# Two last units of a matrix product, taken by tokens, with the output of the first 128 tokens ahead

## The chip, the cores and the metric

One core of a Trainium2 chip runs the kernel. The metric is the device time of one execution in microseconds (us), as the median over several runs; a lower time is better. TensorE (PE) does the matrix products into PSUM banks, VectorE (DVE) and ScalarE (ACT) read PSUM and work elementwise, SyncE (SP) issues the transfers.

## What is computed

The reference is one inference step of a decoder layer for 272 prompt tokens (16 of them meta tokens) and 64 tokens of running sequences. Only its end matters here:

```python
x = x + merged @ w_o
u = jax.nn.relu(rmsnorm(x, g_ffn) @ w_up)
x = x + (u * u) @ w_down
...
y_prompt = rmsnorm(xp, g_final)[:, N_META:]
y_sample = rmsnorm(xs, g_final)
```

So the last product (with `w_down`, 8192 x 2048) gives the final x, whose rows are divided by the root of their mean square, multiplied by `g_final` and stored: 256 prompt rows and 64 sample rows of 2048 numbers in float32.

## The kernel before

The state is kept transposed: `xT` holds x as 16 blocks of 128 channels, each with 320 token columns (prompt tokens 0 to 255, then the 64 samples). A product streams the weights through a ring of four slots (`RING`). A **unit** is one slot: 4 x 128 rows by 256 columns of a weight matrix, 512 KB. ACT writes its high part (L648), DVE the rest (L1006), and TensorE multiplies high by high, high by low and low by high (`blocks`, L1549): 2 column blocks x 3 products x 4 row blocks = 24 matmuls of 128x128 weights by 320 token columns. Four units (2048 rows) make one of the groups that fill an accumulator pair: `ACC[0]` is PSUM banks 0 and 1, `ACC[1]` banks 2 and 3, taken in turn. DVE adds an accumulator to `xT` (L1512), ACT squares the new x into `tmp` (L954) and multiplies x by `g_final` (L958), and DVE sums the squares in `sqacc` (L1516).

The order on every engine is written by hand, and engines wait for each other by semaphores. The tail runs as follows.

- `last_group` (L1891) does the last two groups. Of the last one, `ACC[1]`, units 0 to 2 go as usual; unit 3 goes one column block after the other, each with its own signal (`s_lastb`).
- DVE adds each of the two blocks to `xT` (L1504), ACT squares each (L975), and DVE adds the first one's squares to `sqacc` (L1509), the second goes to TensorE directly.
- TensorE sums the squares over channels by three one-column matmuls with `sqacc` as weights (L1926) and three with `tmp` (L1931) into `M[0]`, which is PSUM bank 4. These are float32, and each counts as two in the profile.
- DVE makes mean and epsilon (L1534), ACT the root (L977), DVE the reciprocal (L1536) and one Newton step of four instructions (`root_step`, L1011), for all three token tiles at once: tile 0 is tokens 0 to 127, tile 1 tokens 128 to 255, tile 2 the 64 samples.
- TensorE transposes `xT` back into token rows (`by_tokens`, L1887): a part is one tile by 512 channels, four transposes into one bank. The 12 parts go in the order of `YPARTS` (L265) through seven banks (`YBANK`).
- DVE (parts 0, 2, ...; L1543) and ACT (parts 1, 3, ...; L987) multiply a part by the root's column into `yo`, and SP stores it (L519): 256 KB for tiles 0 and 1, 128 KB for tile 2.

Of the kernel before, what the change touches and what calls it, by code (L numbers as in the profile page):

```python
# [27 lines left out]
ALU = mybir.AluOpType  # L28
ACT = mybir.ActivationFunctionType
P = 128  # L30
# [7 lines left out]
UK = 4  # L38
# [5 lines left out]
def build(nc, x_prompt, x_sample, state_C, state_n, state_m, state_conv, meta, g_mix, w_in, b_in,  # L44
# [77 lines left out]
    with ExitStack() as ctx:  # L122
# [255 lines left out]
        s_ul = sem("u_low_ready")  # L378
        s_x2 = sem("x2_ready")
        s_x2q = sem("x2_sq_ready")  # L380
        s_x2b = sem("x2_last_block_ready")
# [6 lines left out]
        s_y = sem("y_ready")  # L388
        s_yout = sem("y_stored")
        s_lastb = sem("last_blocks_done")  # L390
        s_gx = sem("x2_times_g_ready")
        s_yodd = sem("y_odd_ready")


        def cut(w):
# [15 lines left out]
        def _(sp):  # L411
# [213 lines left out]
        def _(act):  # L625
# [344 lines left out]
            act.wait_ge(s_tab, 1)  # L970
            a.activation(spart[:, 0], ssum[:], ACT.Sqrt).then_inc(s_tab, 1)
            act.wait_ge(s_ac2, NMG)
            for b in range(GB):
                act.wait_ge(s_x2b, b + 1)
                a.activation(tmp[:, b, 0:TO], xT[:, KB - GB + b, :], ACT.Square).then_inc(s_x2q, 1)  # L975
            act.wait_ge(s_r3, 1)
            a.activation(rcol[:], ssum[:], ACT.Sqrt).then_inc(s_r3a, 1)  # L977
            act.wait_ge(s_x2q, NMG + 1)
            act.wait_ge(s_gx, KB - 1)
            a.activation(xT[:, KB - 1, :], xT[:, KB - 1, :], ACT.Copy, scale=vecT[:, VL + KB - 1:VL + KB]) \  # L980
             .then_inc(s_gx, 1)
            act.wait_ge(s_r3, 6)
            for i, (n, q) in enumerate(YPARTS):
                if i % 2 == 1:
                    nt = P if n < 2 else TS
                    act.wait_ge(s_yt, i + 1)
                    a.activation(yo[0:nt, n, 512 * q:512 * q + 512], ps[0:nt, YBANK[i % len(YBANK)], :], ACT.Copy,  # L987
                                 scale=rcol[0:nt, n:n + 1]).then_inc(s_yodd, 1)

        @block.vector  # L990
        def _(dve):
# [467 lines left out]
            def ffn(c, first=False, last=False):  # L1459
# [25 lines left out]
                def down(jj, tail):  # L1485
                    for pair in range(2):
                        base = U_FF + UCH * c + 4 * NMG + 8 * jj
                        for p in range(NU):
                            if not (tail and pair == 1 and p + LEAD >= NU):
                                split(base, 4 * pair + p + LEAD)  # L1490
                        j = 2 * jj + pair
                        if tail and pair == 1:
                            dve.wait_ge(s_ac2, NMG)
                            v.tensor_tensor(sqacc[:, 0, :], sqacc[:, 0, :], sqacc[:, 1, :], ALU.add).then_inc(s_ac2, 1)
                        if not (tail and pair == 1):
                            dve.wait_ge(unit_used, RING + base + 4 * pair + 4)

                        dve.wait_ge(evacuated, 2 + G_FF + 2 * NMG * c)
                        x2 = xT[:, ds(GB * j, GB), :]
                        if tail and pair == 1:  # L1500
                            for b in range(GB):
                                k = KB - GB + b
                                dve.wait_ge(s_lastb, b + 1)
                                v.tensor_tensor(xT[:, k, :], ACC[pair][:, b, 0:TO], xT[:, k, :],  # L1504
                                                ALU.add).then_inc(s_x2b, 1)
                                if b == 0:
                                    dve.wait_ge(s_x2q, NMG)
                                    dve.wait_ge(s_ac2, NMG + 1)
                                    v.tensor_tensor(sqacc[:, 0, :], sqacc[:, 0, :], tmp[:, 0, 0:TO],  # L1509
                                                    ALU.add).then_inc(s_ac2, 1)  # L1510
# [13 lines left out]
            with dve.Fori(1, NCH - 1) as c:  # L1524
# [1 line left out]
            v.memset(sqacc[:], 0.0).then_inc(s_ac2, 1)  # L1526
            ffn(NCH - 1, last=True)

            dve.wait_ge(s_gx, KB - GB)
            v.tensor_scalar(xT[:, KB - GB, :], xT[:, KB - GB, :], vecT[:, VL + KB - GB:VL + KB - GB + 1], None,  # L1530
                            ALU.mult).then_inc(s_gx, 1)
            dve.wait_ge(s_r3p, 1)
            dve.wait_ge(s_tab, 2)
            v.tensor_scalar(ssum[:], M[0][:, 0:3], 1.0 / D, EPS, ALU.mult, ALU.add).then_inc(s_r3, 1)  # L1534
            dve.wait_ge(s_r3a, 1)
            v.reciprocal(rcol[:], rcol[:]).then_inc(s_r3, 1)  # L1536
            dve.wait_ge(s_r3, 2)
            root_step(rcol[:], ssum[:], rtmp[:], s_r3, 2)
            for i, (n, q) in enumerate(YPARTS):
                if i % 2 == 0:  # L1540
                    nt = P if n < 2 else TS
                    dve.wait_ge(s_yt, i + 1)
                    v.tensor_scalar(yo[0:nt, n, 512 * q:512 * q + 512], ps[0:nt, YBANK[i % len(YBANK)], :],  # L1543
                                    rcol[0:nt, n:n + 1], None, ALU.mult).then_inc(s_y, 1)

        @block.tensor
        def _(pe):
# [58 lines left out]
            def blocks(s, acc, rh, rl, kb, c0, first, last, ks=range(UK), bs=range(GB)):  # L1606

                w, n = s % RING, acc.shape[2]
                for b in bs:
                    for i, (wt, mt) in enumerate(((wh, rh), (wh, rl), (wl, rh))):  # L1610
                        for k in ks:
                            c = c0 + P * b
                            ins = product(acc[:, b, :], wt[:, w, k, c:c + P], mt[:, kb + k, c0:c0 + n],
                                          start=first and i == 0 and k == 0, stop=last and i == 2 and k == UK - 1)
                return ins

# [258 lines left out]
            def by_tokens(parts):  # L1875

                for i in parts:
                    n, q = YPARTS[i]
                    nt = P if n < 2 else TS
                    pe.wait_ge(s_gx, 4 * q + 4)  # L1880
                    if YBANK[i % len(YBANK)] in (2, 3):
                        pe.wait_ge(s_x2b, GB)
                    if i >= len(YBANK):
                        old = i - len(YBANK)
                        pe.wait_ge((s_y, s_yodd)[old % 2], old // 2 + 1)
                    for k in range(4):
                        ins = pe.transpose(ps[0:nt, YBANK[i % len(YBANK)], P * k:P * k + P],  # L1887
                                           xT[:, 4 * q + k, P * n:P * n + nt], ident[:])
                    ins.then_inc(s_yt, 1)

            def last_group():  # L1891

                c, jj = NCH - 1, NMG // 2 - 1
                for pair in range(2):
                    pe.wait_ge(evacuated, G_FF + 2 * NMG * c + NMG + 2 * jj + pair + 1)
                    for u in range(NU - pair):
# [5 lines left out]
                for b in range(GB):  # L1902
# [30 lines left out]
            ins.then_inc(s_r3p, 1)  # L1933
            by_tokens(range(1, len(YPARTS)))


# [26 lines left out]
```

## Time and profile before

| | us |
|---|---|
| median of 3 runs | 1792.91 (1792.64 to 1793.0) |
| the profiled execution | 1792.59 |
| its span, first to last instruction | 1790.8 |

The span is what the profile's times count from (0 to 1790.8); the execution's time is the 1.8 us around it more. PE is the matmuls, PEld the weight loads, which run beside them. A matmul's duration holds a latency that the next one overlaps, so the cost of one in a row is the distance between starts: (busy time of the row less one duration) / (count less one).

### The profile page before, as it was taken

The page shows a single profiled execution, that of the slowest core. Times are in us where ns is not written, and L with a number is a line of the kernel's source. Part 1 is how long each engine was busy: PE and PEld are TensorE (multiplying, and loading weights), DVE is VectorE, ACT ScalarE, POOL GpSimd, SP SyncE. Part 2 cuts the span into 40 slices and gives each one's busy share as a digit, 9 for nine tenths or more (in the row PEclk, how much of TensorE's full clock was granted, in tenths as well). Part 3 has the DMA queues.
Part 4 walks back from the last instruction along what each step waited for, and adds up shares of the span by engine and source line. Part 5 has one row for each costly group of instructions (what it writes and reads, how often), then busy time and mean ns, then how long its engine had stood idle before and what let it go on. Part 6 is the DMA issues. An engine that isn't in the chain of part 4 may idle for free.

```text
span 1790.8 us, 33505 instructions
## 1 busy us (share of the span) xinstructions
PE 1780.1 (99%) x12497; PEld 1773.6 (99%) x12497; DVE 949.2 (53%) x1082; ACT 707.1 (39%) x863; POOL 40.9 (2%) x87
## 2 busy tenths in 40 slices
PE   9999999999999999999999999999999999999998
PEld 8999999999999999999999999999999999999998
DVE  6666657566744444445565544455445544455543
ACT  6345454545533333334443333333333333333443
POOL 2001000000000000000000000000000000000000
PEclk9999999999999999999999999999999999999999
DMA  8546767686655455545445444444444544554452
GB/s 236 153 118 201 189 204 208 197 226 195 184 172 153 146 159 155 149 155 161 152 143 164 157 155 155 154 152 153 157 154 145 162 155 154 153 159 156 141 163 95
DMA packets 293652, 292.86 MB, mean 164 GB/s; under 512 B 10742, under 2 KB 291222, under 8 KB 293608
## 3 DMA queue, kind: packets, MB, share of 16 engines
q1 hardware_dynamic: 282260, 282.12, 51.7%
q10 hardware_dynamic: 11044, 9.81, 1.6%
q8 instruction: 29, 0.48, 0.1%
q0 software_dynamic: 304, 0.34, 0.1%
q14 instruction: 15, 0.12, 0.0%
HBM read 280.05 MB, written 12.17 MB: 163 GB/s over the span
## 4 chain that ended last, share of the span: by engine, by line
PE 99%; DMA 0%; SPq 0%; ACT 0%; ACTq 0%; issue 0%
PE ps L1549 97%; PE ps L1887 0%; DMA raw<-in_w_in_dram 0%; PE ps L1571 0%; PE ps L1705 0%; PE ps L1704 0%; PE ps L1774 0%; PE ps L1776 0%; SPq L417 0%; PE ps L1767 0%; SPq L419 0%; PE ps L1768 0%; PE ps L1770 0%; PE ps L1822 0%; PE ps L1755 0%
## 5 line engine op out<-in xcount | busy, mean ns | idle before, releaser
L1006 DVE TENSOR_TENSOR w_split<-raw,w_split 128x1024 fp32r<-128x1024 f32 x511 | 619.0, 1223 | 552.9 <-ACT w_split L648 549.9
L1549 PE MATMUL ps<-x_high,w_split 128*128 128x320 f32 (+2 forms) x4864 | 807.7, 306 | 0.3 <-ACT w_split L680 0.2
L648 ACT ACTIVATE w_split<-raw 128x1024 fp32r<-128x1024 f32 x511 | 531.7, 1055 | 634.1 <-PE ps L1549 627.2
L1549 PEld LDWEIGHTS ps<-x_high,w_split 128*128 128x128 f32 x4864 | 726.3, 188 | 2.2 <-issue 0.7
L1549 PE MATMUL ps<-x_low,w_split 128*128 128x320 f32 (+2 forms) x2432 | 447.3, 306 | 0.0
L1549 PEld LDWEIGHTS ps<-x_low,w_split 128*128 128x128 f32 x2432 | 375.8, 188 | 0.0
L1549 PE MATMUL ps<-u_high,w_split 128*128 128x320 f32 x2048 | 332.3, 304 | 0.0
L1549 PEld LDWEIGHTS ps<-u_high,w_split 128*128 128x128 f32 x2048 | 302.1, 188 | 0.0
L1549 PE MATMUL ps<-u_low,w_split 128*128 128x320 f32 x1024 | 186.6, 304 | 0.0
L1549 PEld LDWEIGHTS ps<-u_low,w_split 128*128 128x128 f32 x1024 | 156.9, 188 | 0.0
L1549 PE MATMUL ps<-merged_high,w_split 128*128 128x320 f32 x512 | 83.1, 304 | 0.0
L938 ACT ACTIVATE u_high<-u_squared 128x640 f32 (+1 forms) x32 | 23.6, 739 | 137.4 <-DVE u_squared L1475 137.4
L1549 PEld LDWEIGHTS ps<-merged_high,w_split 128*128 128x128 f32 x512 | 75.5, 188 | 0.0
L1549 PE MATMUL ps<-merged_low,w_split 128*128 128x320 f32 x256 | 46.7, 304 | 0.0
L1512 DVE TENSOR_TENSOR x_T<-ps,x_T 128x640 f32 (+1 forms) x31 | 25.6, 825 | 38.4 <-PE ps L1549 38.4
L1470 DVE SCALAR_TENSOR_TENSOR u_relu<-ps,r_bc 128x640 f32<-128x640 f32 x32 | 26.4, 825 | 36.8 <-PE ps L1549 36.8
L1477 DVE TENSOR_TENSOR u_low<-u_squared,u_high 128x640 f32 (+1 forms) x32 | 26.4, 826 | 34.0 <-ACT u_high L938 34.0
L1549 PE MATMUL ps<-y_b_high,w_split 128*128 128x320 f32 x256 | 42.8, 304 | 0.0
L1549 PE MATMUL ps<-h_a_high,w_split 128*128 128x320 f32 x256 | 42.8, 304 | 0.0
L1549 PEld LDWEIGHTS ps<-merged_low,w_split 128*128 128x128 f32 x256 | 39.2, 188 | 0.0
L1549 PEld LDWEIGHTS ps<-y_b_high,w_split 128*128 128x128 f32 x256 | 38.1, 188 | 0.0
L1549 PEld LDWEIGHTS ps<-h_a_high,w_split 128*128 128x128 f32 x256 | 38.1, 188 | 0.0
(306 smaller groups left out, 777.4 us busy)
## 6 DMA issues: line engine op xcount, KB each, us to landing
raw<-in_w_in_dram SPq DMA_DIRECT2D x175, 512.0 KB, 4.0
raw<-in_w_up_dram SPq DMA_DIRECT2D x128, 512.0 KB, 3.8
raw<-in_w_down_dram SPq DMA_DIRECT2D x128, 512.0 KB, 3.4
raw<-in_w_o_dram SPq DMA_DIRECT2D x32, 512.0 KB, 3.9
C_state<-in_state_mlstm_C_dram SPq DMA_DIRECT2D x16, 512.0 KB, 7.1
raw<-in_state_mlstm_C_dram SPq DMA_DIRECT2D x16, 512.0 KB, 4.3
out_dram<-C_state ACTq DMA_DIRECT2D x8, 1024.0 KB, 8.2
raw<-in_p_a_dram SPq DMA_DIRECT2D x16, 512.0 KB, 4.5
```

Of the source, the lines that this page charges most:

```text
L648: a.activation(wh[:, s % RING, :, w0:w0 + GC], raw[:, s % RING], ACT.Copy).then_inc(high_done, 1)
L938: a.activation(uh[:, ds(GB * j, GB), T0:T], uq[:], ACT.Copy).then_inc(s_uh, 1)
L1006: v.tensor_tensor(wl[:, s % RING, :, w0:w0 + GC], raw[:, s % RING], wh[:, s % RING, :, w0:w0 + GC].bitcast(F32), ALU.subtract).then_inc(lo ...
L1470: v.scalar_tensor_tensor(ur[:], ACC[pair][:, :, 0:TO], 0.0, scale_u, ALU.max, ALU.mult) \
L1477: v.tensor_tensor(ul[:, ds(GB * j, GB), T0:T], uq[:], uh[:, ds(GB * j, GB), T0:T].bitcast(F32), ALU.subtract).then_inc(s_ul, 1)
L1512: v.tensor_tensor(x2, ACC[pair][:, :, 0:TO], x2, ALU.add).then_inc(evacuated, 1)
L1549: return pe.matmul(out, lhsT, rhs, start=start, stop=stop)
```

## The change

The last two units (2 and 3 of the last group) are done in two halves by tokens. The first half takes token columns 0 to 127 and goes on in `ACC[1]`; the second takes columns 128 to 319 and starts anew in `ACC[0]`, so that for these tokens x gets both accumulators added. Each half is 48 matmuls. `s_x2b`, `s_y`, `s_yodd` and `s_lastb` are renamed to `s_x2h`, `s_yd`, `s_ya` and `s_lasth`. The sums of tile 0 (`first_sums`) stand in the middle of the second half, its root and reciprocal on ACT and DVE beside the rest of it. Parts are ordered anew, first tile 0, then tiles 1 and 2 in turn; ACT now takes the even parts and DVE the odd ones.

```diff
-        YPARTS = [(0, 0), (0, 1), (0, 2), (1, 0), (1, 1), (1, 2), (2, 0), (2, 1), (2, 2), (0, 3), (1, 3), (2, 3)]
+        YPARTS = [(0, 0), (0, 1), (0, 2), (0, 3)] + [(n, q) for q in range(4) for n in (1, 2)]
+        YHALF = [slice(0, P), slice(P, TO)]
+        YCOLS = [slice(0, 1), slice(1, 3)]
...
-                sp.wait_ge((s_y, s_yodd)[i % 2], i // 2 + 1)
+                sp.wait_ge((s_ya, s_yd)[i % 2], i // 2 + 1)
...
+            def square_last(half):
+                act.wait_ge(s_x2h, 2 * half + 1)
+                a.activation(tmp[:, :, YHALF[half]], xT[:, KB - GB:KB, YHALF[half]], ACT.Square).then_inc(s_x2q, 1)
+
+            def root_of(half):
+                act.wait_ge(s_r3, 6 * half + 1)
+                a.activation(rcol[:, YCOLS[half]], ssum[:, YCOLS[half]], ACT.Sqrt).then_inc(s_r3a, 1)
+
+            def times_g(half):
+                act.wait_ge(s_x2q, NMG + half)
+                x2 = xT[:, KB - 1, YHALF[half]]
+                a.activation(x2, x2, ACT.Copy, scale=vecT[:, VL + KB - 1:VL + KB]).then_inc(s_gx, 1)
+
+            def out(i):
+                n, q = YPARTS[i]
+                nt = P if n < 2 else TS
+                act.wait_ge(s_r3, 6 if n == 0 else 12)
+                act.wait_ge(s_yt, i + 1)
...
+            square_last(0)
+            times_g(0)
+            root_of(0)
+            out(0)
+            square_last(1)
+            times_g(1)
+            out(2)
+            root_of(1)
+            for i in range(4, len(YPARTS), 2):
+                out(i)
...
+            def x2_last(half, acc):
+                dve.wait_ge(s_lasth, 2 - acc)
+                x2 = xT[:, KB - GB:KB, YHALF[half]]
+                v.tensor_tensor(x2, ACC[acc][:, :, YHALF[half]], x2, ALU.add).then_inc(s_x2h, 1)
...
+            x2_last(0, 1)
+            for b in range(GB):
+                dve.wait_ge(s_x2q, NMG)
+                dve.wait_ge(s_ac2, NMG + 1 + b)
+                v.tensor_tensor(sqacc[:, 0, YHALF[0]], sqacc[:, 0, YHALF[0]], tmp[:, b, YHALF[0]],
+                                ALU.add).then_inc(s_ac2, 1)
+            times_g(0)
+            x2_last(1, 1)
+            scale_last(0)
+            dve.wait_ge(s_x2h, 2)
+            x2_last(1, 0)
+            out(1)
+            times_g(1)
+            out(3)
+            scale_last(1)
+            for i in range(5, len(YPARTS), 2):
+                out(i)
...
-                    pe.wait_ge(s_gx, 4 * q + 4)
+                    pe.wait_ge(s_gx, 4 * q + 4 + (GB if n > 0 and q == 3 else 0))
                     if YBANK[i % len(YBANK)] in (2, 3):
-                        pe.wait_ge(s_x2b, GB)
+                        pe.wait_ge(s_x2h, 2)
+                    if YBANK[i % len(YBANK)] in (0, 1):
+                        pe.wait_ge(s_x2h, 3)
...
+            def first_sums():
+
+                pe.wait_ge(s_ac2, NMG + 1 + GB)
+                pe.matmul(M[0][:, 0:1], sqacc[:, 0, 0:P], ones[:, 0:1], start=True, stop=True).then_inc(s_r3p, 1)
...
-                for b in range(GB):
-                    blocks(7, ACC[1][:, :, 0:TO], uh, ul, UK * (NU - 1), T0, False, True,
-                           bs=(b,)).then_inc(s_lastb, 1)
+                for half, c in enumerate(YHALF):
+                    if half == 1:
+                        pe.wait_ge(evacuated, G_FF + 2 * NMG * NCH + 1)
+                    for u in (NU - 2, NU - 1):
+                        if half == 1 and u == NU - 1:
+                            first_sums()
+                        ins = blocks(4 + u, ACC[1 - half][:, :, c], uh, ul, UK * u, T0,
+                                     half == 1 and u == NU - 2, u == NU - 1, c.start)
+                    ins.then_inc(s_lasth, 1)
...
-            pe.wait_ge(s_ac2, NMG + 2)
+            by_tokens(range(0, 2))
             both = sqacc[:].rearrange("p b t -> p (b t)")
-            for n in range(3):
-                pe.matmul(M[0][:, n:n + 1], both[:, P * n:P * n + P], ones[:, 0:1], start=n == 0, stop=False,
+            pe.wait_ge(s_r3, 1)
+            for n in (1, 2):
+                pe.matmul(M[0][:, n:n + 1], both[:, P * n:P * n + P], ones[:, 0:1], start=n == 1, stop=False,
                           skip_group_check=True)
-            by_tokens(range(0, 1))
+            by_tokens(range(2, 3))
             pe.wait_ge(s_x2q, NMG + 1)
-            for n, nt in enumerate((P, P, TS)):
-                ins = pe.matmul(M[0][0:nt, n:n + 1], tmp[:, 1, P * n:P * n + nt], ones[:, 0:1], start=False,
-                                stop=n == 2, skip_group_check=True)
+            for n, nt in ((1, P), (2, TS)):
+                for b in range(GB):
+                    ins = pe.matmul(M[0][0:nt, n:n + 1], tmp[:, b, P * n:P * n + nt], ones[:, 0:1], start=False,
+                                    stop=n == 2 and b == 1, skip_group_check=True)
             ins.then_inc(s_r3p, 1)
-            by_tokens(range(1, len(YPARTS)))
+            by_tokens(range(3, len(YPARTS)))
```

On DVE, `times_g` multiplies the other last block by `g_final`, `scale_last(half)` is the old mean, reciprocal and Newton step for the columns of one half, and `out` the old scaling. The old loops that these replace are left out above.

## Rows read from the trace of the kernel before

**Rows 1.** The page, engines' shares, the chain that ended last, weight loads (busy, mean ns).

```profile
PE 1780.1 (99%) x12497; PEld 1773.6 (99%) x12497; DVE 949.2 (53%) x1082; ACT 707.1 (39%) x863; POOL 40.9 (2%) x87
...
PE 99%; DMA 0%; SPq 0%; ACT 0%; ACTq 0%; issue 0%
...
L1549 PEld LDWEIGHTS ps<-x_high,w_split 128*128 128x128 f32 x4864 | 726.3, 188 | 2.2 <-issue 0.7
```

**Rows 2.** The chain in order of time, 1765 to 1791 (start us, us, what).

```profile
1764.88 11.76 PE ps L1549 x83
...
1776.68 0.83 PE ps L1926 x6
...
1778.01 0.55 PE ps L1931 x6
1778.55 4.97 PE ps L1887 x44
...
1783.55 0.68 ACT y_out L987
```

**Rows 3.** Timeline of the last unit's matmuls (start us, us, engine, line, operation, tiles).

```profile
1774.21 1.30 PE L1549 MATMUL ps<-u_high,w_split 128*128 128x320 f32 x8
...
1775.91 0.73 PE L1549 MATMUL ps<-u_high,w_split 128*128 128x320 f32 x4
```

**Rows 4.** Timeline of weight loads, near the start and at the last sums.

```profile
8.08 0.30 PEld L1549 LDWEIGHTS ps<-x_high,w_split 128*128 128x128 f32 x2 [0.39 <-issue]
...
1776.68 0.74 PEld L1926 LDWEIGHTS ps<-ones,sq_acc 128*128 128x128 f32 x6 [0.29 <-DVE sq_acc L1509]
```

**Rows 5.** Timeline of matmuls of 512, 208 and 320 columns, one after another.

```profile
228.57 0.49 PE L1549 MATMUL ps<-rows_split,chosen_head 128*128 128x512 f32 x2
228.90 0.33 PE L1549 MATMUL ps<-x_high,w_split 128*128 128x320 f32 x1
```

**Rows 6.** Matmuls grouped by form, whole span (busy us, mean ns of one).

```profile
L1549 PE MATMUL ps<-rows_split,chosen_head 128*128 128x208 f32 x4 | 1.0, 260 | 0.0
```

**Rows 7.** Timeline of DVE and ACT, 1763 to 1784.

```profile
1763.08 0.82 DVE L1512 TENSOR_TENSOR x_T<-ps,x_T 128x640 f32<-128x640 f32 x1 [1.02 <-PE ps L1549]
...
1763.94 0.74 ACT L954 ACTIVATE tmp<-x_T 128x640 f32<-128x640 f32 x1 [3.14 <-DVE x_T L1512]
...
1766.71 1.23 DVE L1006 TENSOR_TENSOR w_split<-raw,w_split 128x1024 fp32r<-128x1024 f32 x1 [1.17 <-ACT w_split L648]
...
1775.05 0.49 DVE L1504 TENSOR_TENSOR x_T<-ps,x_T 128x320 f32<-128x320 f32 x1 [6.71 <-PE ps L1549]
...
1775.63 0.47 ACT L975 ACTIVATE tmp<-x_T 128x320 f32<-128x320 f32 x1 [8.86 <-DVE x_T L1504]
...
1778.59 0.16 DVE L1534 TENSOR_SCALAR mean_sq_cols<-ps 128x3 f32<-128x3 f32 x1 [1.13 <-PE ps L1931]
...
1780.03 2.46 ACT L987 ACTIVATE y_out<-ps,r_cols 128x512 f32<-128x512 f32 x4 [0.58 <-PE ps L1887]
1780.03 4.04 DVE L1543 TENSOR_SCALAR y_out<-ps,r_cols 128x512 f32<-128x512 f32 x6
```

**Rows 8.** The store line L519 (issue ns min/median/max, first and last start; landing us).

```profile
L519 SPq DMA_DIRECT2D out_dram<-y_out x12: 374/578/748, 1780.8 to 1787.2; - x12
...
DMA to landing us min/median/max: 2.5/3.3/3.6
```

**Rows 9.** Busy time by stretch; last columns granted clock, DMA share, GB/s.

```profile
1778.00:1779.00 1.00, 1.00 (x12) 0.97 (x11) 0.16 (x1) 0.21 (x2) 0.00 (x0) 1.00 0.00 0
...
1785.00:1786.00 1.00, 0.00 (x0) 0.00 (x0) 0.00 (x0) 0.00 (x0) 0.00 (x0) 1.00 1.05 379
1786.00:1787.00 1.00, 0.00 (x0) 0.00 (x0) 0.00 (x0) 0.00 (x0) 0.00 (x0) 1.00 0.99 275
1787.00:1788.00 1.00, 0.00 (x0) 0.00 (x0) 0.00 (x0) 0.00 (x0) 0.00 (x0) 1.00 0.95 176
1788.00:1789.00 1.00, 0.00 (x0) 0.00 (x0) 0.00 (x0) 0.00 (x0) 0.00 (x0) 0.56 1.04 389
```

More of the change, by code:

```diff
@@ L380, in build @@
         s_x2q = sem("x2_sq_ready")
-        s_x2b = sem("x2_last_block_ready")
+        s_x2h = sem("x2_last_tokens_ready")
         s_ac2 = sem("sq_acc2_step")
@@ L387, in build @@
         s_yt = sem("y_transposed")
-        s_y = sem("y_ready")
+        s_yd = sem("y_ready_dve")
         s_yout = sem("y_stored")
-        s_lastb = sem("last_blocks_done")
+        s_lasth = sem("last_tokens_done")
         s_gx = sem("x2_times_g_ready")
-        s_yodd = sem("y_odd_ready")
+        s_ya = sem("y_ready_act")
         def cut(w):
@@ L972, in _ @@
             act.wait_ge(s_ac2, NMG)
-            for b in range(GB):
[L974 to L988, printed above, removed]
+            def square_last(half):
[13 more added lines that the diff above has]
+                act.wait_ge(s_yt, i + 1)
+                a.activation(yo[0:nt, n, 512 * q:512 * q + 512], ps[0:nt, YBANK[i % len(YBANK)], :], ACT.Copy,
+                             scale=rcol[0:nt, n:n + 1]).then_inc(s_ya, 1)
+            square_last(0)
[8 more added lines that the diff above has]
+                out(i)
         @block.vector
@@ L1500, in down @@
                         if tail and pair == 1:
[L1501 to L1510, printed above, removed]
                             continue
@@ L1527, in _ @@
             ffn(NCH - 1, last=True)
[L1529 to L1536, printed above, removed]
@@ new lines, in times_g, with scale_last @@
+            def times_g(half):
+                dve.wait_ge(s_x2q, NMG + half)
+                x2 = xT[:, KB - GB, YHALF[half]]
+                v.tensor_scalar(x2, x2, vecT[:, VL + KB - GB:VL + KB - GB + 1], None, ALU.mult).then_inc(s_gx, 1)
+            def scale_last(half):
+                c = YCOLS[half]
+                dve.wait_ge(s_r3p, half + 1)
+                dve.wait_ge(s_tab, 2)
+                v.tensor_scalar(ssum[:, c], M[0][:, c], 1.0 / D, EPS, ALU.mult, ALU.add).then_inc(s_r3, 1)
+                dve.wait_ge(s_r3a, half + 1)
+                v.reciprocal(rcol[:, c], rcol[:, c]).then_inc(s_r3, 1)
+                dve.wait_ge(s_r3, 6 * half + 2)
+                root_step(rcol[:, c], ssum[:, c], rtmp[:, c], s_r3, 6 * half + 2)
@@ new lines, in out @@
+            def out(i):
+                n, q = YPARTS[i]
+                nt = P if n < 2 else TS
+                dve.wait_ge(s_yt, i + 1)
+                v.tensor_scalar(yo[0:nt, n, 512 * q:512 * q + 512], ps[0:nt, YBANK[i % len(YBANK)], :],
+                                rcol[0:nt, n:n + 1], None, ALU.mult).then_inc(s_yd, 1)
+            x2_last(0, 1)
[4 more added lines that the diff above has]
+                                ALU.add).then_inc(s_ac2, 1)
@@ L1604, in gates, with blocks @@
                 ins.then_inc(s_gp, 1)
-            def blocks(s, acc, rh, rl, kb, c0, first, last, ks=range(UK), bs=range(GB)):
+            def blocks(s, acc, rh, rl, kb, c0, first, last, t0=0):
                 w, n = s % RING, acc.shape[2]
-                for b in bs:
+                m0 = c0 + t0
+                for b in range(GB):
                     for i, (wt, mt) in enumerate(((wh, rh), (wh, rl), (wl, rh))):
-                        for k in ks:
+                        for k in range(UK):
                             c = c0 + P * b
-                            ins = product(acc[:, b, :], wt[:, w, k, c:c + P], mt[:, kb + k, c0:c0 + n],
+                            ins = product(acc[:, b, :], wt[:, w, k, c:c + P], mt[:, kb + k, m0:m0 + n],
                                           start=first and i == 0 and k == 0, stop=last and i == 2 and k == UK - 1)
@@ L1895, in last_group @@
                     pe.wait_ge(evacuated, G_FF + 2 * NMG * c + NMG + 2 * jj + pair + 1)
-                    for u in range(NU - pair):
+                    for u in range(NU - 2 * pair):
                         pe.wait_ge(s_ul, 1 + NMG * c + 2 * u + 2)
@@ L1901, in last_group @@
                 pe.wait_ge(low_done, RING + U_FF + UCH * c + 4 * NMG + 8 * jj + 8)
-                for b in range(GB):
-                    blocks(7, ACC[1][:, :, 0:TO], uh, ul, UK * (NU - 1), T0, False, True,
-                           bs=(b,)).then_inc(s_lastb, 1)
+                for half, c in enumerate(YHALF):
[7 more added lines that the diff above has]
+                    ins.then_inc(s_lasth, 1)
             up(0, 0, {1: rms_product})
@@ L1921, in _ @@
             last_group()
-            pe.wait_ge(s_ac2, NMG + 2)
+            by_tokens(range(0, 2))
             both = sqacc[:].rearrange("p b t -> p (b t)")
-            for n in range(3):
-                pe.matmul(M[0][:, n:n + 1], both[:, P * n:P * n + P], ones[:, 0:1], start=n == 0, stop=False,
+            pe.wait_ge(s_r3, 1)
+            for n in (1, 2):
+                pe.matmul(M[0][:, n:n + 1], both[:, P * n:P * n + P], ones[:, 0:1], start=n == 1, stop=False,
                           skip_group_check=True)
-            by_tokens(range(0, 1))
+            by_tokens(range(2, 3))
             pe.wait_ge(s_x2q, NMG + 1)
-            for n, nt in enumerate((P, P, TS)):
-                ins = pe.matmul(M[0][0:nt, n:n + 1], tmp[:, 1, P * n:P * n + nt], ones[:, 0:1], start=False,
-                                stop=n == 2, skip_group_check=True)
+            for n, nt in ((1, P), (2, TS)):
+                for b in range(GB):
+                    ins = pe.matmul(M[0][0:nt, n:n + 1], tmp[:, b, P * n:P * n + nt], ones[:, 0:1], start=False,
+                                    stop=n == 2 and b == 1, skip_group_check=True)
             ins.then_inc(s_r3p, 1)
-            by_tokens(range(1, len(YPARTS)))
+            by_tokens(range(3, len(YPARTS)))
 _INS = ["x_prompt", "x_sample", "state_mlstm_C", "state_mlstm_n", "state_mlstm_m", "state_conv", "meta_tokens",
```

10 lines of the change are left out of this document (1 added, 9 removed).

## The prediction

> **What bounds the kernel now.** I read the page first: TensorE is busy for 99% of the span and the chain that ended last lies on it almost whole [rows 1]. The reader is to see that nothing off TensorE can matter before the last units. The chain in order of time then shows where TensorE stops being the end [rows 2]: the products run to 1776.64 (1764.88 + 11.76), then come three short steps of sums and transposes, and with 1783.55 + 0.68 the compute is over. The span is 1790.8, so 14.2 us follow the last product, and the change touches only these and the two units (48 matmuls) before them. The DVE and ACT timeline splits the 14.2 [rows 7]: 3.39 from 1776.64 to the first output row at 1780.03 (column sums, root), then 10.77 of scaling and storing. In that second stretch the engines stop at 1784.2 and the DMA share stands near 1 [rows 9]: it is bound by the stores, 12 of them on SP's queue, issued from 1780.8 to 1787.9 [rows 8].
>
> **The halves.** Twelve matmuls of 320 columns take 1.70 us (1774.21 to 1775.91) [rows 3], so 0.142 each and 6.80 for 48; with the room for the next one at 1776.48 (1775.91 + 4 x 0.142), units 2 and 3 begin at 1769.68. Their last split ends at 1767.94 (1766.71 + 1.23) [rows 7], so asking for both units' splits at once costs nothing. The change runs these two units twice, once over 128 columns and once over 192: 96 matmuls, each with its own weight load. What does one take? Two loads of the split weights that nothing held up end within 0.30 us [rows 4], and one lasts 0.19 [rows 1]: they stand 0.11 apart. The one-column sums, whose streaming is nothing, show the same: six loads in 0.74, so (0.74 - 0.19) / 5 = 0.11. Streaming costs less than that at these widths: the 512 column matmul at 228.57 is followed by one of 208, which lasts 0.26 and so starts at 228.80, and the next starts at 228.90 [rows 5, 6]; 0.23 and 0.10 make 0.43 ns a column, 0.066 for 128 and 0.093 for 192. The two overlap, so the larger sets the spacing: 0.11 a matmul, and narrower columns save nothing. At 0.1105 the halves take 96 x 0.1105 = 10.61, with 0.22 for the two records of first_sums 10.83 in place of 6.80: **+4.05**. The last product ends about 1780.70. The bounds of a spacing are the streaming alone (0.066 and 0.093) and 0.12 (what 208 columns have over their streaming, 0.01, on top of the load).
>
> **What lies beside the second half.** The first half's result leaves at about 1775.2. DVE's addition over 2x128 columns costs 0.43, read between 0.82 for 640 and 0.49 for 320; ACT's square 0.42 by the same rule (0.74 and 0.47) [rows 7]; two additions of 0.29 follow, by the same rule. The sums are ready near 1776.8, and TensorE asks for them in the middle of the second half, at 1777.6: no wait, 0.8 us of slack. The first root takes as long as now, 1778.59 to 1780.03 = 1.44, and is there by 1779.5, under the half. The root is hidden, but what follows it isn't: by_tokens of parts 0 and 1 stands behind the whole of last_group on TensorE, so no output row of tile 0 can leave before 1780.7. What that half hides is 1.44 us of small DVE steps, and the addition of the first accumulator for the other tokens.
>
> **The second root, step by step.** From 1780.70: DVE adds 384 columns, 0.56, to 1781.30. TensorE meanwhile transposes parts 0 and 1 (44 transposes take 4.97 [rows 2], so 0.45 a part). ACT's out(0) starts at 1781.2 and stands ahead of the square, which comes 0.59 later (four of ACT's outputs in 2.46 [rows 7]); square 0.53, to 1782.32. TensorE has by then done two sums (0.45) and part 2 (0.45), and does four more, eight records: 0.78 by the six that take 0.55 [rows 2]; out at 1783.25. Then a new wait: DVE has out(3) queued ahead of scale_last(1), and out(3) waits for part 3, which TensorE transposes after those sums (0.45 and 0.17 until it is out): 1783.79, and 0.66 on DVE (six in 4.04). The root of 1.44 follows, and the first row of tile 1 starts at 1785.9. So 5.19 where 3.39 stood: **+1.80**, of which 1.2 is out(3). Bounds: +0.6 if out(3) cost nothing, +2.3 with 0.1 more in each of five handovers. times_g on both engines and out(1), out(2) lie under these waits and cost nothing; without that cover they cost 0.3 to 0.6 each.
>
> **The stores.** Four of 12 (tile 0, 1.05 MB) are issued between 1782 and 1784.6 and have landed by 1787.1 (2.5 each [rows 8]), so they no longer collide. Eight stay, 1.57 MB, from a first issue at 1786.6 on (1785.9 and the 0.69 of one of ACT's outputs). Now the first landing is 1780.8 + 2.5 = 1783.3 and the last 1787.2 + 3.3 = 1790.5 [rows 8]: 11 steps of 0.65. Eight need 2.5 + 7 x 0.65 = 7.05, with 0.3 of ending to 1794.0. By bytes: 1.05 MB less at 380 GB/s is 2.75 off 10.77, to 1793.9. The alternation could add a gain: the three small stores that stand together now are what 275 and 176 GB/s at a share of 0.99 and 0.95 show, against 379 and 389 around them [rows 9], some 0.31 MB or 0.8 us lost. A store of 64 partitions seems to hold its engines as long as one of 128. The Trainium skill (SBUF — State Buffer, section Door 1: The DMA port swizzle) says that partitions 0 to 63 reach only half of the DMA ports. By that rule each store loads this half alike, 128 KB, in whatever order, and alternating gives nothing: 1794.0; the rate of 176 agrees with it. Without it the sum would be 1793.1. I take 1793.7, so 7.8 in place of 10.77: **-2.95**. SP issues eight in 8 x 0.58 at the median, which runs ahead of the landings.
>
> **Sum:** 4.05 + 1.80 - 2.95 = +2.9. The profiled execution took 1792.59 with a span of 1790.8, 0.32 under the median of 1792.91; I put the same difference on the median: **1795.8**. About 0.2% (3.6 us) is what a measurement of this kernel can tell from no change, so this is slower, but hardly to be told. Own range 1794.3 to 1797.2: stores -0.6 to +0.3, second chain -1.2 to +0.5, spacing up to 0.115 (+0.4).
>
> **Rivals.** (1) Loads hidden: the narrow matmuls go at their streaming [rows 5, 6], 48 x (0.066 + 0.093) = 7.6 and 0.2 of sums, +1.0 in place of +4.05: 1792.8, no change. For it: the 208-column row, whose load lay under the 512 columns before it; against: both rows of loads at 0.11 [rows 4]. The Trainium skill (TensorE: Matmul & The Clock Gate, section Back-to-back issue gap) gives about 81 ns for 128 columns with a load each, by which the first half would take 3.9 and the end come 1.4 earlier; no stream here shows it, and the loads' 0.11 speaks against it. (2) Slower for good: half the time the array waits for weights, and the granted clock falls from 2.4 to 1.2 GHz in the halves. Every matmul at the lower level costs 0.11 more; 7 of them decide, since 0.7 us separate the forecast from 1796.5. The second half alone gives +5.3: 1801. Against it: the stretch with sums and transposes kept the full clock, and it reads 0.56 only in 1788 to 1789, long after TensorE's last transpose [rows 2, 9]. (3) The second root is not held by out(3), because the sums take longer or part 3 less: 1.2 back, 1794.6.
>
> **How the numbers follow.** Forecast 0.75, of it 0.23 above 1796.5; loads hidden 0.11, of it 0.02 below 1789.3; clock 0.06; (3) 0.08. Slower 0.23 + 0.06 = 0.29, faster 0.02, the rest 0.69. The range takes in rival (1) and the top of the forecast, 1792.4 to 1797.2.
>
> **What would show it.** Right: matmuls 0.11 apart in both halves, the last product at 1780.7, the first root between 1778 and 1779.5, DVE idle before out(3), first row of tile 1 near 1785.9, and no dip between small stores, though the eight landings still 0.6 or more apart. Wrong: a spacing under 0.1; a granted clock under 1; stores that end less than 7 us after 1785.9, or a stall of TensorE before first_sums.

## The result and the profile after

The changed kernel takes 1796.27 us (median of 13 runs), the kernel before 1792.82 in the same rounds: a ratio of 1.0021, with a 95% interval of 1.0014 to 1.0029. It is slower by 3.45, where 2.9 was forecast; the forecast called that hardly to be told from no change, and the interval excludes no change. One of the 13 executions was a slow one of 5089.65, and without it the median is the same. The profiled execution took 1796.69 with a span of 1795.0.

The page of the profile reads as before [rows 1], TensorE busy for 99%, so again only the last 25 us say anything. First the timeline of the changed kernel over the two halves and the second root, PE, PEld, DVE and ACT in one order of time (start, duration, engine, line):

```profile
1770.90 0.61 PE L1585 MATMUL ps<-u_low,w_split 128*128 128x128 f32 x4
1771.29 0.97 PEld L1585 LDWEIGHTS ps<-u_high,w_split 128*128 128x128 f32 x8
1771.35 1.06 PE L1585 MATMUL ps<-u_high,w_split 128*128 128x128 f32 x8
1772.18 0.53 PEld L1585 LDWEIGHTS ps<-u_low,w_split 128*128 128x128 f32 x4
1772.24 0.61 PE L1585 MATMUL ps<-u_low,w_split 128*128 128x128 f32 x4
...
1776.74 1.06 PE L1585 MATMUL ps<-u_high,w_split 128*128 128x192 f32 x8
...
1777.06 0.69 DVE L1568 TENSOR_TENSOR sq_acc<-sq_acc,tmp 128x128 f32<-128x128 f32 x2 [0.54 <-ACT tmp L978]
...
1777.63 0.61 PE L1585 MATMUL ps<-u_low,w_split 128*128 128x192 f32 x4
...
1778.53 0.30 PE L1933 MATMUL ps<-ones,sq_acc 128*128 128x1 f32 x2
...
1780.07 0.16 DVE L1036 TENSOR_TENSOR r_cols<-r_cols,r_tmp 128x1 f32<-128x1 f32 x1
...
1782.13 0.69 ACT L994 ACTIVATE y_out<-ps,r_cols 128x512 f32<-128x512 f32 x1 [2.87 <-PE ps L1926]
...
1782.71 0.51 ACT L978 ACTIVATE tmp<-x_T 128x384 f32<-128x384 f32 x1
1782.84 9.17 SPq L521 DMA_DIRECT2D out_dram<-y_out  x12
...
1784.83 0.75 DVE L1561 TENSOR_SCALAR y_out<-ps,r_cols 128x512 f32<-128x512 f32 x1 [1.25 <-PE ps L1926]
1785.50 0.15 DVE L1551 TENSOR_SCALAR mean_sq_cols<-ps 128x2 f32<-128x2 f32 x1
...
1786.91 2.42 ACT L994 ACTIVATE y_out<-ps,r_cols 128x512 f32<-128x512 f32 x4 [1.02 <-DVE r_cols L1036]
```

The reader is to see four things. Eight matmuls of 128 columns go from 1771.35 to 1772.24, 0.111 each, and eight of 192 columns from 1776.74 to 1777.63, 0.111 as well: where 320 columns took 0.142 [rows 3], neither width goes below the weight load. The sums of the first 128 tokens are ready at 1777.75 (1777.06 + 0.69), TensorE comes for them at 1778.53, and the first root is done at 1780.23, under the half. ACT's output of part 0 (1782.13) stands ahead of its square (1782.71). And DVE has stood idle for 1.25 before part 3 at 1784.83, with the second root (L1551) right behind it.

That 0.111 is the time of a load, and not a fixed cost of each matmul, is borne out by the one-column sums behind the halves: four loads of 128 weight columns, then four of 64 (the sample rows).

```profile
1783.28 0.52 PEld L1983 LDWEIGHTS ps<-ones,tmp 128*128 128x128 f32 x4 [0.21 <-ACT tmp L978]
...
1783.82 0.31 PEld L1983 LDWEIGHTS ps<-ones,tmp 128*64 128x64 f32 x4
```

One load of 128 columns lasts 0.19 there, so four stand (0.52 - 0.19) / 3 = 0.11 apart; one of 64 lasts 0.14, so these stand (0.31 - 0.14) / 3 = 0.06 apart, with one column streamed in either case. These are plain float32 weights; no run gives the split weights fewer columns.

The chain of waits in order of time gives the ends of the stages:

```profile
1764.86 13.83 PE ps L1585 x113
1778.69 0.14 PE ps L1933 x2
1778.83 2.77 PE ps L1585 x24
1781.60 0.87 PE ps L1926 x8
...
1783.31 0.90 PE ps L1983 x8
...
1784.83 0.03 DVE y_out L1561
...
1786.91 2.06 DVE y_out L1561 x3
```

The last product ends at 1781.60. Before, it ended at 1776.64 [rows 2]; but units 2 and 3 also begin later in this execution, at 1770.51 where the prediction had 1769.68. That start lies between 1769.4 and 1771.7 in the profiles of the table below, behind some 1770 us of nearly the same work, so I count from it. Then DVE's wait for part 3 stands in the chain, which in [rows 2] ran over TensorE up to the last output, and from 1786.91 the stores are left. Busy time by stretch (the last three columns are granted clock, DMA share and GB/s), to be held against [rows 9]:

```profile
1770.00:1776.00 6.00, 6.00 (x55) 6.00 (x54) 0.00 (x0) 0.00 (x0) 0.00 (x0) 1.00 0.00 0
1776.00:1782.00 6.00, 6.00 (x56) 6.00 (x56) 2.90 (x12) 1.02 (x3) 0.00 (x0) 1.00 0.00 0
...
1789.00:1791.00 2.00, 0.00 (x0) 0.00 (x0) 0.63 (x1) 0.33 (x1) 0.00 (x0) 0.94 0.91 278
1791.00:1793.00 2.00, 0.00 (x0) 0.00 (x0) 0.00 (x0) 0.00 (x0) 0.00 (x0) 0.50 0.92 277
```

The granted clock stays at 1.00 (2.4 GHz) through both halves. The stores move 278 and 277 GB/s, even now where [rows 9] swing between 389 and 176. From start to end of the tail, with all runs that were taken apart this way:

| run | median us, against before | units 2, 3 to last product | to first row of tile 1 | from there to the end |
|---|---|---|---|---|
| before | - | 6.96 | 3.39 | 10.77 |
| after | +3.45 | 11.09 | 5.31 | 8.09 |
| e1, halves alone | +4.44 | 10.86 | 3.74 | 11.5 |
| e9, e1 with the code fetch earlier | +4.27 | 10.86 | 3.75 | 10.9 |
| e3, after, out(3) behind the root | +3.52 | 11.09 | 4.07 | 9.7 |
| e7, after, code fetch earlier | +3.43 | 11.09 | 5.32 | 8.1 |
| e8, e7 and e3 together | +3.18 | 11.09 | 4.08 | 8.8 |
| e10, e8 with one unit in halves | +1.98 | 8.90 | 4.70 | 8.6 |
| e11, e8 with two store queues | +2.78 | 11.09 | 4.35 | 8.8 |
| e12, before, small stores on both sides | +0.14 | 6.96 | 3.93 | 10.5 |

Each median is set against the kernel before in the same rounds. The intervals are some 0.1% (1.6 us) to each side, so medians of neighbouring rows are not told apart by them; what tells them apart is the three columns, each from one profiled execution.

### The profile page after: what moved, and what is told of

The parts are those of the page before. It is cut to its first block, busy times and chain, and to the rows that moved or that the text cites. A ratio compares the mean times of both kernels' runs of the same rounds, so it can differ in the third digit from the quotient of the medians.

```text
span 1795.0 us, 33624 instructions
## 1 busy us (share of the span) xinstructions
PE 1783.8 (99%) x12547; PEld 1777.3 (99%) x12547; DVE 951.3 (53%) x1091; ACT 707.6 (39%) x865; POOL 41.4 (2%) x87
## 4 chain that ended last, share of the span: by engine, by line
PE 99%; DMA 0%; SPq 0%; DVE 0%; issue 0%; ACT 0%; ACTq 0%; DVEq 0%
PE ps L1585 97%; DMA raw<-in_w_in_dram 0%; PE ps L1607 0%; PE ps L1741 0%; PE ps L1742 0%; PE ps L1811 0%; DVE y_out L1561 0%; PE ps L1926 0%; PE ps L1813 0%; SPq L419 0%; PE ps L1804 0%; SPq L421 0%; PE ps L1805 0%; PE ps L1807 0%; PE ps L1983 0%
## 5 line engine op out<-in xcount | busy, mean ns | idle before, releaser
L1585 PE MATMUL ps<-u_high,w_split 128*128 128x320 f32 (+2 forms) x2080 | 335.8, 303 | 0.0
L1585 PE MATMUL ps<-u_low,w_split 128*128 128x320 f32 (+2 forms) x1040 | 188.6, 303 | 0.0
```

Of the source, the lines that this page charges most:

```text
L1585: return pe.matmul(out, lhsT, rhs, start=start, stop=stop)
```

## The experiments

**e1 and e9: the halves alone.** The kernel before, with units 2 and 3 in two halves that both go on in `ACC[1]`; sums, root, order and stores as before.

```diff
-                    for u in range(NU - pair):
+                    for u in range(NU - 2 * pair):
...
-                for b in range(GB):
-                    blocks(7, ACC[1][:, :, 0:TO], uh, ul, UK * (NU - 1), T0, False, True,
-                           bs=(b,)).then_inc(s_lastb, 1)
+                for c in (slice(0, P), slice(P, TO)):
+                    for u in (NU - 2, NU - 1):
+                        for b in range(GB):
...
```

> The kernel before with one part of the change alone: its last two units run over token columns 0 to 127 and then 128 to 319, in the same accumulator; nothing else is moved. If a weight load of 0.11 us sets the distance of narrow matmuls, 96 of them take 96 x 0.1117 = 10.7 us in place of 6.8: +3.9, up to +4.3, since the last column block gets shorter (12 x 0.112 in place of 12 x 0.142) and the sum of the block before it then comes 0.3 late. If the loads are hidden and streaming sets the distance: +0.8 to +1.0.

Measured 1797.23, a ratio of 1.0024 (1.0015 to 1.0034), +4.44. The products take 3.90 more (96 matmuls at 0.111 and no first_sums among them), which is the price by the weight load; the rival with hidden loads falls. Another 0.35 is in the chain: the last column block now takes 12 x 0.111 in place of 12 x 0.142, so it covers 0.37 less of the first block's square.

The rest was in the stores: 11.5 in place of 10.77 in the profiled execution, which took 0.91 more than the median, and some 0.2 by the medians. It seems to have a cause of its own. In the page's third part, the queues, q8 "instruction" fetches code in packets of 16 KB; 29 of them run before, 30 in e1 and in the changed kernel, whose line this is, with the store line of e1 below it (SP's time to issue, shortest, median and longest, in ns):

```profile
q8 instruction: 30, 0.49, 0.1%
```

```profile
L519 SPq DMA_DIRECT2D out_dram<-y_out x12: 375/508/1825, 1785.6 to 1792.8; - x12
```

The thirtieth comes at 1787.2 in e1 and at 1786.7 in the changed kernel, among the stores, and its packet takes 1.2 and 1.4 us there. In e1 one issue took 1.83 us; it began at 1786.99, just ahead of the packet. For e9, e7 and e8 one pass of TensorE's last loop was written out, so that blocks of its code end elsewhere; in e7 the last packet then comes at 1775.8, ahead of the stores, which also shows that it is TensorE's code:

```diff
-            with pe.Fori(0, NMG // 2 - 1) as jj:
+            down(NCH - 1, 0)
+            with pe.Fori(1, NMG // 2 - 1) as jj:
                 down(NCH - 1, jj)
```

> The halves alone in the kernel before, with the fetch moved ahead of the stores in the same way. By the distance of 0.1117 alone +3.9, up to +4.1 with the late sum, against the kernel before; the earlier run without the move took +4.4, and the difference is then the fetch. If the fetch costs nothing there: +4.4 again.

Measured 1796.96, +4.27: the stores are back at 10.9, the longest issue takes 0.75, and 3.90 + 0.36 is left. That the packet cost e1 its 0.6 rests on these two profiles; the medians, 0.17 apart, don't tell it.

The profile of e9 holds one thing more, its windows and TensorE's timeline behind the sums:

```profile
1784.00:1787.00 3.00, 3.00 (x16) 3.00 (x15) 2.53 (x8) 1.63 (x3) 0.00 (x0) 0.50 0.17 63
```

```profile
1783.30 6.69 PE L1888 MATMUL ps<-ident,x_T 128*128 128x128 f32 x44
```

The granted clock is 0.50 (1.2 GHz) here while TensorE transposes, behind the halves and the sums, and the 44 transposes take 6.69 us where e1, at 1.00 in the same stretch, needs 5.02. The outputs come later, but the stores still end as before: the last output is made at 1790.70, and SP issues the last store at 1791.9. In the tails of the other profiles the clock falls only after TensorE's last transpose; why it fell earlier here stays open.

**e2: the order alone.** The kernel before with the new `YPARTS`, nothing else.

```diff
-        YPARTS = [(0, 0), (0, 1), (0, 2), (1, 0), (1, 1), (1, 2), (2, 0), (2, 1), (2, 2), (0, 3), (1, 3), (2, 3)]
+        YPARTS = [(0, 0), (0, 1), (0, 2), (0, 3)] + [(n, q) for q in range(4) for n in (1, 2)]
```

> The kernel before with the new order of the 12 output parts alone: tile 0 first, then stores of 256 KB and of 128 KB in turn. If a store of 64 partitions holds the half of the DMA paths that it uses as long as one of 128 partitions does, the order gives nothing: -0.3 to +0.3. If stores cost by their bytes and the dip between three small stores is lost time, it goes: -0.8.

Measured 1792.80, a ratio of 1.0001 (0.9992 to 1.001): nothing. The windows of e2, same columns as above, show why:

```profile
1785.00:1786.00 1.00, 0.00 (x0) 0.00 (x0) 0.00 (x0) 0.00 (x0) 0.00 (x0) 1.00 1.06 356
1786.00:1787.00 1.00, 0.00 (x0) 0.00 (x0) 0.00 (x0) 0.00 (x0) 0.00 (x0) 1.00 1.01 299
1787.00:1788.00 1.00, 0.00 (x0) 0.00 (x0) 0.00 (x0) 0.00 (x0) 0.00 (x0) 1.00 0.98 307
1788.00:1789.00 1.00, 0.00 (x0) 0.00 (x0) 0.00 (x0) 0.00 (x0) 0.00 (x0) 1.00 1.04 287
```

The dip to 176 [rows 9] is gone, and so is the peak of 389: the same bytes are spread evenly. That is what the Trainium skill (SBUF — State Buffer, section Door 1: The DMA port swizzle) gives, by which partitions 0 to 63 lie behind one half of the ports, so that a small store loads that half as long as a large one; the trace agrees, in that the time stays while the dip goes. The time alone doesn't show the paths to be the cause, since a step set by SP's issuing would keep it too; e12 below changes the paths alone.

**e3, e7 and e8: out(3) and the code fetch.** e3 is the changed kernel with two lines of DVE exchanged; e7 is the changed kernel with the fetch earlier (the diff of e9); e8 has both.

```diff
             times_g(1)
-            out(3)
             scale_last(1)
+            out(3)
```

> The changed kernel with one exchange on DVE: the mean and root of the second part go ahead of output part 3 instead of behind it. The first row of tile 1 then comes 1.2 us earlier. If the second root sets the end, the time falls by 1.2. If the stores do, part 3 joins the eight others: nine stores from 1.2 us earlier on at 0.62 each, so 0.5 to 0.7 less in all.

> The changed kernel, with the first pass of the last loop over column groups written out on TensorE; the order of the work is the same, but TensorE's code is some 390 instructions longer, so that the last block of code is fetched some 10 us earlier, ahead of the stores and not among them. In the changed kernel that fetch lay at 1786.7 and the store of part 3 landed 3.8 after its issue, the later ones 2.5 to 3.0 after theirs. If the fetch only delays that one store: -0.3 to 0 against the changed kernel. If it holds up the whole queue in most executions: -1 or more.

> As the run before, and output part 3 behind the second root as in the earlier exchange, which gave nothing: there SP's issue of one store took 1.84 us right after a block of code was fetched. If that fetch ate the gain, it comes now: -0.5 to -0.7 against the run with part 3 ahead, since nine stores at 0.62 then set the end (-1.2 if the root does). If the exchange gives nothing by itself: 0.

Measured: e3 1796.31, ratio 1.0018 (1.0009 to 1.0027); e7 1796.12, 1.0019 (1.001 to 1.0029); e8 1795.87, 1.0017 (1.0008 to 1.0026). The chain does what was expected: in e3 and e8 the first row of tile 1 comes 4.07 and 4.08 after the last product in place of 5.31. But the time doesn't follow. For e3 the profile of the store line shows one cause:

```profile
L521 SPq DMA_DIRECT2D out_dram<-y_out x12: 333/480/1837, 1782.3 to 1791.6; - x12
```

One issue took 1.84 us where the median is 0.48. It began at 1786.79, and TensorE's code packet at 1787.0; that the packet held it up is argued from the times. They repeat in e1, and with the fetch gone from there none is over 0.59 in e8 and 0.75 in e9; but e11 below has issues of 1.17 and 1.27 with no packet near. In e8 the other cause stands alone. With out(3) behind the root, its store is the ninth of the last stretch: nine stores take 8.85 where eight take 8.07 (e7). Of the 1.24 that the chain gains, 0.78 goes to one more step of the stores. By the medians e8 is 0.25 under e7, where 0.5 to 0.7 was expected and the tails differ by 0.46; their intervals are wider than that.

**e10: one unit in halves.** e8 with unit 2 in one piece and unit 3 alone in halves, first_sums behind it, ACT's square ahead of its first output, and DVE's first root behind its last addition. The diff shows TensorE alone.

```diff
-                    for u in range(NU - 2 * pair):
+                    for u in range(NU - pair):
...
-                    for u in (NU - 2, NU - 1):
-                        if half == 1 and u == NU - 1:
-                            first_sums()
...
+                    ins = blocks(3 + NU, ACC[1 - half][:, :, c], uh, ul, UK * (NU - 1), T0, half == 1, True, c.start)
                     ins.then_inc(s_lasth, 1)
+                first_sums()
```

> e8 with the last unit alone in halves; the one before it goes in one piece over 320 columns. First_sums stands at the end of the second half, and ACT squares the second half before it outputs part 0. The step of the prediction by which a narrow matmul costs its weight load says that one unit in halves costs half of 4.05: the last product ends 2.0 us earlier than in the changed kernel. The tail grows: both roots now lie behind the last product, tile 0's first row comes about 2.0 after it in place of 0.5, tile 1's about 4.1 in place of 4.1 to 5.3, so if the stores go on from there as in e8 the time is 1794 to 1794.6; if the store of tile 0 holds up the rest, 1795 to 1795.5.

Measured 1794.84, a ratio of 1.001 (1.0001 to 1.0019), +1.98; between the two expected ranges. The timeline of TensorE in e10 shows both spacings in one kernel, eight matmuls of 320 columns from 1771.64 to 1772.78 and eight of 128 from 1774.75 to 1775.64:

```profile
1771.64 1.30 PE L1585 MATMUL ps<-u_high,w_split 128*128 128x320 f32 x8
1772.78 0.73 PE L1585 MATMUL ps<-u_low,w_split 128*128 128x320 f32 x4
...
1774.75 1.06 PE L1585 MATMUL ps<-u_high,w_split 128*128 128x128 f32 x8
1775.64 0.61 PE L1585 MATMUL ps<-u_low,w_split 128*128 128x128 f32 x4
```

The products cost 8.90 - 6.96 = 1.94, half of the 3.90 of e1's two units. Tile 0's first row comes 2.3 after the last product, later than in e8, and the end is still earlier: from the last product on e10 takes 13.3 and e8 12.9, so what e8 has besides, the second unit's halves and its order on ACT and DVE, bought 0.4 of tail for 2.2 of products and sums.

**e11: two queues for the stores.** e8, with the stores of ACT's parts issued by ACT.

```diff
-                sp.wait_ge((s_ya, s_yd)[i % 2], i // 2 + 1)
+                if i % 2 == 0:
+                    continue
...
+                sp.wait_ge(s_yd, i // 2 + 1)
...
             for i in range(4, len(YPARTS), 2):
                 out(i)
+                store(i)
```

> The changed kernel with the code fetch ahead of the stores and out(3) behind the second root (e8), and ACT now issues the stores of its own six parts on its own queue, SP those of DVE's six. In e8 the nine stores from 1787.63 on took 7.65, 0.65 each. If SP's issuing sets this pace, two queues at 0.65 each bring it to where ACT's own 0.69 of output and some 0.6 of issue, 1.3 a part for its last four, set the end: the last landing about 1 us earlier, 1794.9 in place of 1795.87. If the transfers set it, however they are issued, the time stays within 0.3 of e8 or rises, as ACT's parts come later.

Measured 1795.64, a ratio of 1.0015 (1.0006 to 1.0024), +2.78. That is 0.23 under e8 by the medians and 0.40 against the kernel before: the theory that the transfers set the pace has it within 0.3 of e8 or above, the theory that SP's issuing does 1 us under it. It is nearer to the transfers. The two store lines, SP's first:

```profile
L523 SPq DMA_DIRECT2D out_dram<-y_out x6: 362/542/1266, 1782.2 to 1788.8; - x6
```

```profile
L1004 ACTq DMA_DIRECT2D out_dram<-y_out x6: 338/344/367, 1782.3 to 1789.1; - x6
...
DMA to landing us min/median/max: 2.6/3.3/4.2
```

Counted from the first row of tile 1, the last issue begins after 5.2 in e8 (1792.0) and after 4.2 in e11 (1789.1); and yet the end is 8.8 after that row in both. What SP no longer waits for, the transfers take: the longest landing is 4.2 in place of 3.3.

**e5, e12 and e6: small stores on both sides.** The kernel before, with parts 1 and 3 of the 64 sample rows computed and stored in partitions 64 to 127 (a fourth column of sums gives their roots). e5 has three new small tiles ahead of the operands of the later products in memory, e12 behind all. e6 is e12 with two sample parts to one store.

```diff
+        def rows_of(n, q):
+            if n < 2:
+                return slice(0, P), n, slice(P * n, P * n + P)
+            if q % 2 == 0:
+                return slice(0, TS), 2, slice(2 * P, 2 * P + TS)
+            return slice(P - TS, P), 3, slice(TO - P, TO)
...
-                sp.dma_start(dst, yo[0:P if n < 2 else TS, n, c]).then_inc(s_yout, 16)
+                sp.dma_start(dst, yo[rows_of(n, q)[0], n, c]).then_inc(s_yout, 16)
```

> The kernel before with sample parts 1 and 3 computed and stored from partitions 64 to 127 instead of 0 to 63; bytes, stores and their order are the same. If stores are bound by the half of the paths that partitions 0 to 63 use, this half carries 10 parts in place of 12: 2 x 0.65 = 1.3 less, at least 0.8. If SP's issuing binds: no change, -0.2 to +0.2. The root has one more column of sums, two to three matmuls of 0.11 each: up to +0.3 against it.

> e5 with its three small tiles placed last, so that no other tile's address moves: the kernel before, twelve stores, the sample's parts 1 and 3 computed and stored in partitions 64 to 127. If the 48 bytes were the cause of e5's 15.8 us, the 320 column matmuls stand 0.1417 apart again and the time is that of the kernel before within 1 us. Of what is left, the balance of the store's paths gives -0.3 by the tail of e5 (-0.33 in the stores, +0.5 in the sums), so 1792.8 to 1793.0; -0.8 or more would mean that paths, and not the issuing, bind the stores.

> The kernel before with sample parts 1 and 3 in partitions 64 to 127, each stored together with its neighbour: 10 stores of 256 KB in place of 8 of 256 KB and 4 of 128 KB, the same bytes. The small tiles of the added column stand behind all others, so that no address moves. If each store costs SP's issue and the paths 0.6 to 0.65 whatever its rows: -1.3 in the stores. The added column of sums costs 0.4 to 0.5 in the chain ahead of the root. Together -0.7 to -1.0 against the kernel before. If only the bytes count: 0 to +0.5.

e5 took 1808.55, a ratio of 1.0088 (1.0074 to 1.0101): a miss by 16 us, for a reason that has nothing to do with stores (below). e12 took 1793.00, 1.0001 (0.9992 to 1.001). Its windows over the stores:

```profile
1782.00:1784.00 2.00, 1.97 (x19) 1.73 (x16) 2.00 (x5) 1.81 (x3) 0.00 (x0) 1.00 0.93 316
1784.00:1786.00 2.00, 0.00 (x0) 0.00 (x0) 0.63 (x1) 0.68 (x1) 0.00 (x0) 1.00 1.04 366
1786.00:1788.00 2.00, 0.00 (x0) 0.00 (x0) 0.00 (x0) 0.00 (x0) 0.00 (x0) 1.00 0.97 324
```

Two microseconds of the kernel before from 1786 on move 225 on average (275 and 176 [rows 9]), here 324. That balance brings only 0.26 in the stores (10.77 to 10.51), and the added column of sums costs 0.54 ahead of them. SP's 12 issues stand 0.57 apart (6.3 in 11 steps), as before the change (0.58, 1780.8 to 1787.2 [rows 8]), hardly under the 0.65 of the landings. I read this as two limits close together, the transfers' paths at 0.65 a store and SP's issuing at nearly 0.6, where lifting one (e11, e12) leaves the other. The second is argued, not shown: an issue takes 0.37 for the first store and up to 0.66 with others under way, so it may itself wait for the transfers, whose engines read 0.93 to 1.04 busy here. Both lifted in one kernel was not tried.

e6 took 1802.10, a ratio of 1.0052 (1.0039 to 1.0066), where a gain of 0.7 to 1.0 was expected. Its windows:

```profile
1792.00:1794.00 2.00, 0.00 (x0) 0.00 (x0) 0.00 (x0) 0.00 (x0) 0.00 (x0) 0.50 0.13 51
1794.00:1796.00 2.00, 0.00 (x0) 0.00 (x0) 0.00 (x0) 0.00 (x0) 0.00 (x0) 0.50 0.13 43
```

A share of 0.13 of 16 engines is two engines, and at 50 GB/s they carry the last 0.5 MB, the two merged stores, for 10 us. The merged store's target is written as 2 x 64 rows x 512. The Trainium skill (DMA: Bandwidth & Descriptors, section Why a DMA increments its semaphore by 16 and not by 1) says that a transfer goes over the largest number of engines, up to 16, that divides the slowest dimension of both sides; here that is 2, and the trace agrees.

## Why the prediction was right, point by point

The median of 1796.27 lies 0.47 above 1795.8 and inside the range. By its own steps:

- **The halves** (+4.05): right. 11.09 in place of 6.96 is +4.13, at 0.111 a matmul for both widths; e1 and e10 give the same price alone and for one unit, and the loads of 64 columns at 0.06 speak for the load as its cause. Rival (1) falls with it, and the Trainium skill's 81 ns at 128 columns (TensorE: Matmul & The Clock Gate, section Back-to-back issue gap) is not met by this stream, whose loads set 111 ns.
- **The first root hidden** (0): right, with 0.78 to spare before first_sums (1778.53 - 1777.75) and done 1.37 before the last product.
- **The second root** (5.19 for 3.39): 5.31, so +1.92 for +1.80; the 0.12 over is in the main the eight sums, 0.90 in the chain for 0.78. Each wait named is in the rows: ACT's output ahead of its square, DVE's idle time before out(3), the root behind it.
- **The stores** (7.8 for 10.77): 8.09, so -2.68 for -2.95, the largest miss of the sum. The steps as worked out hold: the first of the last eight landings comes 3.18 after the first row (0.69 and 2.5 were put), the others 0.64 apart on average (1790.09 to 1794.56 in seven steps; 0.65 was put), the end 0.44 after the last (0.3). They gave 1794.0, or 8.1. From that I took 0.3 off for the alternation, as a value between the step and the sum without the dip. That was the mistake: e2 measures the alternation as 0.01.
- **The clock**, rival (2): 1.00 in both halves, here and in every profile with halves. As a steady cost it falls. It is not without ground: in e9 the clock dropped to 0.50 some 3 us behind the halves, and cost 44 transposes 1.67 us.
- **out(3)**, rival (3): it falls, since DVE did wait 1.25 for part 3. Its price was wrong besides. I let 1.2 of the chain come back whole, to 1794.6. e8 gains 1.24 in the chain against e7 and 0.46 in the tail, since the store of part 3, which in the changed kernel goes out while the chain waits, becomes the ninth behind it. The terms of chain and stores are not independent: what stands ahead of the root can leave the last stretch.

The sum of the measured terms is 4.13 + 1.92 - 2.68 = 3.37, against 3.45 between the medians. What the prediction did not have is the thirtieth code packet; e7 shows that it costs the changed kernel 0.02 by the tail (0.15 by the medians, inside their uncertainty). The own range is not quite the sum of its parts: the three bounds named make 1794.0 to 1797.0, not 1794.3 to 1797.2, which changes nothing here.

No version here beats the kernel before: e2 and e12 equal it, and every run with a unit in halves is above it. The halves pay 0.111 twice for a weight whose 320 columns took 0.142; loading it once for both widths was not tried.

## What to carry to other kernels

Where the weight load sets the pace of narrow matmuls, cutting a product by its columns makes two loads' time of each matmul (0.22 in place of 0.142 here), and the tail that it starts earlier must give back more than that. When a chain and a queue of stores follow each other, price them together: an item moved from before the chain to behind it lengthens the queue by its own step. And before changing the order of stores, ask whether issue or paths set their step: here neither a second queue nor balanced paths brought over 0.4.

## What the runs showed that I had not expected

**48 bytes cost 16 us.** e5 and e12 are the same program but for the place of three tiles of 16 bytes a partition. In e5 they stand ahead of the right-hand operands of the later products and move them, and most of their matmuls slow down. The timeline of TensorE in e5, then in e12:

```profile
1749.72 1.32 PE L1560 MATMUL ps<-u_high,w_split 128*128 128x320 f32 x8
1750.88 0.74 PE L1560 MATMUL ps<-u_low,w_split 128*128 128x320 f32 x4
1751.46 1.32 PE L1560 MATMUL ps<-u_high,w_split 128*128 128x320 f32 x8
```

```profile
1750.43 1.30 PE L1560 MATMUL ps<-u_high,w_split 128*128 128x320 f32 x8
1751.56 0.73 PE L1560 MATMUL ps<-u_low,w_split 128*128 128x320 f32 x4
1752.13 1.15 PE L1560 MATMUL ps<-u_high,w_split 128*128 128x320 f32 x7
```

Twelve take 1.74 in e5 and 1.70 in e12, 0.0033 more each; 4608 matmuls have moved operands (u 3072, merged 768, h_a and y_b 384 each), which makes 15.4 of the 15.6 between the two. The products with x, whose tiles did not move, stay at 0.142; the 64 matmuls with `q_masked`, which moved, also stay as they were (399 ns each). Which addresses are good was not looked for.

**A code packet among the stores** takes 1.2 to 1.4 us. Beside one, an issue on SP took 1.84 in e3 and 1.83 in e1; in the changed kernel the store in flight (part 3) landed after 3.8 us, where no store of e7 took over 3.2.

**A store whose target has an outer dimension of 2** went over two DMA engines at about 50 GB/s (e6).
